# Bias tiles in two DMAs of 64 and 10 rows, and another order of ScalarE's work within an attention turn

## The chip, the cores and the metric

The kernel runs on all 8 cores of one Trainium2 chip, one program on every core, each with its own slice of the tokens. The metric is the device time in microseconds (us) of the slowest core. Below, PE is TensorE, DVE is VectorE, ACT is ScalarE, POOL is GpSimd and SP is SyncE, whose queue issues nearly all DMAs here.

## The reference

One layer of a diffusion backbone is computed for 128 context tokens and 1024 latent tokens: a modulated norm, one input projection, neighbourhood attention (8 heads) beside an mLSTM (4 heads), an output projection, and a gated MLP. What matters here is the attention: a dense softmax over keys with an additive bias.

```python
def row_block(args):
    qr, kb, vb, br = args
    s_loc = jnp.einsum('bqhd,bkhd->bhqk', qr, kb).astype(jnp.float32) * scale + br[None]
    s_ctx = jnp.einsum('bqhd,bphd->bhqp', qr, k_ctx).astype(jnp.float32) * scale
    p = jax.nn.softmax(jnp.concatenate([s_loc, s_ctx], axis=-1), axis=-1).astype(v.dtype)
    return (jnp.einsum('bhqk,bkhd->bqhd', p[..., :n_loc], vb)
            + jnp.einsum('bhqp,bphd->bqhd', p[..., n_loc:], v_ctx))
```

On a core, the queries are 148 tokens of its own, and the keys are 768: 640 near tokens and 128 context tokens. The window and the learned position bias are put together into one table per core, of 8 heads x 148 queries x 768 keys, in which a key outside of the window has -1e30.

## The kernel before

The program has three stages, one after the other, with a barrier between them: `project` (modulation, norm, input projection), `mix` (mLSTM and attention) and `finish` (output projection, second norm, MLP). The weights come through all stages as one stream of slices of 128 x 512 floats. SP loads them in pairs (512 KB a DMA, line 214) into a ring, and a slot of the ring is loaded again once the slices in it were used.

The change lies in `mix`. Its attention is worked in 16 units (`UNITS`): unit n is head n // 2 and one half of the core's queries, `QT` = 74 rows. The work is a pipeline of turns: in turn n each engine does its part for several units, in an order that the code writes out.

- PE, turn n: the scores of unit n (`at_scores`, L1204 and L1205), the six transposes of the probabilities of unit n-2 (`at_turn`, L1215), the product with the values of unit n-3 (`at_values`, L1229). Ahead of the attention's first turns stand the last pieces of the mLSTM; `head_sums` (L1237) stands at the end of turn 3 and in turn 4.
- DVE, turn n: `add_bias` of unit n (L1387), which adds the bias tile to the scores and finds the row maximum in one instruction; the reciprocal of a sum (L1379); in turns 2 to 17 one product of the modulation with a weight slice (`mod_slice`, L1402 and L1405); in turns 10 to 18 the rounding of one slice of the output projection (L233), whose remainder POOL then works out (L242). In turns 4, 9 and 11 some work of the mLSTM is between these: `take_sums` (L1392), L1438 and L1441, and L1446.
- ACT, turn n: `take_head` of unit n-4 (L1311, from PSUM, scaled), `take_probs` of unit n-2 (L1305, copies the transposed probabilities from PSUM), `exps` of unit n (L1299, the exponentials with their sums).
- SP, turn n: the bias tile of unit n+3 (`load_bias`, L1116), then a pair of weight slices in every second turn (L214).

A bias tile is 74 rows of 768 floats, 222 KB. There are three buffers; the tile of unit n+3 can be issued once `add_bias` of unit n is done (semaphore `biased`), and `add_bias` waits until its tile has landed (`bias_in`, which a DMA raises by 16). `at_scores(n)` waits for `add_bias(n-2)`, since the scores have two PSUM buffers from there on. `at_values(n)` waits for `take_probs(n)` and for `take_head(n-2)`.

Of the kernel before, what the change touches and what calls it, by code (L numbers as in the profile page):

```python
# [58 lines left out]
QT = OWN // 2  # L59
# [957 lines left out]
UNITS = AH * 2  # L1017


def mix(nc, io, keep, w):  # L1020

    with ExitStack() as ctx:
        def sb(name, shape, dt=F32):
            return ctx.enter_context(nc.sbuf_tensor(name, shape, dt))

        def sem(name):
            return ctx.enter_context(nc.semaphore(name))
# [3 lines left out]
        k_ml, v_ml, q_ml, kT, v_at, qT, rows, w_cols = (keep[n] for n in ("k_ml", "v_ml", "q_ml", "kT", "v_at", "qT", "rows", "w_cols"))  # L1031
# [14 lines left out]
        bias = [sb(f"mx_bias{j}", [P, KEYS]) for j in range(3)]  # L1046
# [36 lines left out]
        bias_in = [sem(f"mx_bias_in{j}") for j in range(3)]  # L1083
# [20 lines left out]
        def bank(pair, n, width):  # L1104
            return big[pair][:, n % 2 * BLK:n % 2 * BLK + width]

        def score_bank(n):

            return (singles if n == 1 else big[n % 2])[0:QT, 0:KEYS]

        @block.sync
        def _(sp):
            def load_bias(n):
                if n >= 3:
                    sp.wait_ge(biased, n - 2)
                sp.dma_start(bias[n % 3][0:QT, :], io["bias"][n]).then_inc(bias_in[n % 3], 16)  # L1116

            sp.dma_start(causal[:, :, :, :], io["causal"]).then_inc(causal_in, 16)
            sp.dma_start(state[:, :, :, :], io["start"]).then_inc(start_in, 16)
            for n in range(3):  # L1120
                load_bias(n)
            sp.dma_start(io["new_k"], kT[:, :, 0:OWN]).then_inc(outs, 16)
            sp.dma_start(io["new_v"], v_at[:, 0:2, :]).then_inc(outs, 16)
            sp.dma_start(io["new_m"], keep["m_out"][:, :]).then_inc(outs, 16)
            ahead = PLACE["m", MOD_BLOCKS - 2, 0] + R
            w.load(sp, ahead // 2 * 2)
            sp.wait_ge(state_done, N)
            sp.dma_start(io["new_state"], state[:, :, :, :]).then_inc(outs, 16)
            for n in range(UNITS):
                if n + 3 < UNITS:  # L1130
                    load_bias(n + 3)
                w.load(sp, (ahead + sum(m < n for m in MOD_AT)) // 2 * 2)
            w.load(sp, (ahead + 2 * KT) // 2 * 2)
            sp.wait_ge(outs, 64)
# [130 lines left out]
        @block.scalar  # L1265
        def _(act):
            link = Links(act, act_link)

            def spread(n):
                act.wait_ge(bc_done, n + 1)  # L1270
                if n >= 3:
                    act.wait_ge(nd_read, n - 2)
                act.activation(bc[n % 3][:, :], bank(0, n, NR), ACT.Copy).then_inc(bc_read, 1)

            def weights(n):
                act.wait_ge(dm_done, n + 1)
                act.activation(dm[n % 2][:, :, :], dm[n % 2][:, :, :], ACT.Exp).then_inc(w_done, 1)

            def spread_n(n):

                act.wait_ge(state_done, n + 1)
                if n >= 2:
                    act.wait_ge(nd_done, n - 1)
                act.activation(n_rep[n % 2][:, :], ones[:, :], ACT.Identity, scale=state[:, n % 2, n // 2, MD:HD]).then_inc(n_done, 1)

            for t in range(2):
                act.wait_ge(turned, t + 1)
                act.activation(k_own[:, :, t, :], one[2 + t][:, :].rearrange("p (h n) -> p h n", h=MH), ACT.Copy).then_inc(turned_read, 1)
            spread(0)
            for n in range(N):  # L1290
                if n + 1 < N:
                    spread(n + 1)
                weights(n)
                spread_n(n)

            def exps(n):
                act.wait_ge(biased, n + 1)
                p = prob[n % 3][0:QT, :]
                act.activation(p, p, ACT.Exp, scale=-1.0, bias=low[0:QT, n:n + 1], accum_out=total[0:QT, n:n + 1]).then_inc(expd, 1)  # L1299

            def take_probs(n):
                act.wait_ge(turned_p, n + 1)
                if n >= 2:
                    act.wait_ge(summed, n - 1)
                act.activation(probT[n % 2], one[n % 2][:, 0:AT * QT].rearrange("p (t n) -> p t n", t=AT), ACT.Copy).then_inc(taken, 1)  # L1305

            def take_head(n):

                act.wait_ge(summed, n + 1)
                act.wait_ge(inverted, n + 1)  # L1310
                act.activation(heads[0:QT, n % 2, n // 2 * AD:(n // 2 + 1) * AD], one[2 + n % 2][0:QT, 0:AD], ACT.Identity, scale=total[0:QT, n:n + 1])\  # L1311
                   .then_inc(heads_taken, 1)

            for n in range(UNITS + 4):
                if n >= 4:
                    take_head(n - 4)
                if 2 <= n <= UNITS + 1:
                    take_probs(n - 2)
                if n < UNITS:
                    exps(n)  # L1320
                if n == 1:
                    act.wait_ge(both, 1)
                    act.activation(hsq, num[:, 0, :, :], ACT.Square).then_inc(h_sq, 1)
                if n == GATED - 2:
                    act.wait_ge(h_sum_read, 2)
                    link.wait(act.activation(den[:, 0, :, :], den[:, 0, :, :], ACT.Ln, scale=1.0 / MD, bias=keep["eps"][:, 0:1]))
                    act.activation(den[:, 0, :, :], den[:, 0, :, :], ACT.Exp, scale=-0.5).then_inc(h_rstd, 1)
                if n == GATED + 1:
                    act.wait_ge(h_out, 1)
                    act.activation(mixed[:, HP:, 0, :], num[:, 1, :, :], ACT.Copy).then_inc(ml_hi, 1)  # L1330
        @block.vector
        def _(dve):
# [48 lines left out]
            def add_bias(n):  # L1381

                dve.wait_ge(scored, n + 1)
                dve.wait_ge(bias_in[n % 3], 16 * (n // 3 + 1))
                if n >= 3:
                    dve.wait_ge(turned_p, n - 2)
                dve.tensor_tensor_reduce(prob[n % 3][0:QT, :], score_bank(n), bias[n % 3][0:QT, :], -1.0, 3e38, ALU.add, ALU.min,  # L1387
                                         low[0:QT, n:n + 1]).then_inc(biased, 1)
# [19 lines left out]
            for n in range(N):  # L1408
                log_weights(n)
                queries(n)  # L1410
                new_state(n)
                weigh(n)
                if n == N - 1:
                    add_bias(0)
                if n:
                    take(n - 1)
            add_bias(1)
            take(N - 1)

            for n in range(UNITS + 4):  # L1420
                if n == 4:
                    take_sums(0)
                if 2 <= n < UNITS:
                    add_bias(n)
                if n == 4:
                    take_sums(1)
                if 2 <= n <= UNITS + 1:
                    invert(n - 2)
                if n in MOD_AT:
                    mod_slice(MOD_AT.index(n))  # L1430
                if PRE_FROM <= n < PRE_FROM + S:
                    w.dve(dve, [PRE[n - PRE_FROM]])
                if n == 0:
                    dve.wait_ge(nd_read, N)
                    dve.tensor_tensor(num[:, 0, :, :], num[:, 0, :, :], num[:, 1, :, :], ALU.add).then_inc(both, 1)
                if n == GATED:
                    dve.wait_ge(h_rstd, 1)
                    link.wait(dve.tensor_tensor(num[:, 0, :, :], num[:, 0, :, :], den[:, 0, :, :], ALU.mult))  # L1438
                    for h in range(MH):
                        g = COLS["ml_gain"].start + h  # L1440
                        op = dve.scalar_tensor_tensor(out=num[:, 1, h, :], in0=num[:, 0, h, :], scalar=cols[:, g:g + 1], in1=keep["o_gate"][:, h, :],  # L1441
                                                      op0=ALU.mult, op1=ALU.mult)
                    op.then_inc(h_out, 1)
                if n == GATED + 2:
                    dve.wait_ge(ml_hi, 1)
                    dve.tensor_tensor(mixed[:, HP:, 1, :], num[:, 1, :, :], mixed[:, HP:, 0, :].bitcast(F32), ALU.subtract)  # L1446
# [531 lines left out]
```

## Time and profile before

| What | Value |
|---|---|
| median of 3 runs | 535.76 us (534.29 to 536.6) |
| profiled execution, its own time | 534.23 us |
| span of its slowest core (core 1) | 532.4 us |
| spans of the other cores | 526.2 to 530.9 us |
| busy on core 1: PE, DVE, ACT, POOL | 89%, 71%, 48%, 16% of the span |
| mean granted clock of PE, by core | 0.948 to 0.958 |

A span runs from the first to the last instruction of a core; the execution's own time lies 1.8 us above it. A busy share over the whole span is a mean over stages that have different limits; the attention's turns lie between about 286 and 365 us. Idle time in the views is put down to what ended it; "issue" there means that the profile shows no instruction that ended it. A granted clock of 1.00 is 2.4 GHz, 0.50 is 1.2 GHz.

### The profile page before, as it was taken

How to read it: one execution, taken by the hardware profiler on the slowest of the kernel's cores; microseconds unless marked ns; L12 is line 12 of the kernel's file. 1: busy time of each engine (PE TensorE's matmuls, PEld its weight loads, DVE VectorE, ACT ScalarE, POOL GpSimd, SP SyncE). 2: the span in 40 equal slices, each digit the busy share in tenths (PEclk: the TensorE clock that was granted, in tenths of full speed). 3: DMA queues.
4: the chain of work that ended last, by engine and by line, in shares of the span. 5: the costliest groups of instructions: out<-in, count | busy, mean ns of one | idle time of the engine just before them, and what ended most of it. 6: DMA issues, size and time to landing. Idle time of an engine off the chain costs nothing. (4 is left out here: it accounts for less than half of the span.)

```text
span 532.4 us, 7961 instructions; the slowest of 8 cores (526.2 to 532.4 us)
## 1 busy us (share of the span) xinstructions
PE 471.5 (89%) x2881; PEld 396.8 (75%) x2881; DVE 377.0 (71%) x722; ACT 255.8 (48%) x490; POOL 83.6 (16%) x57
## 2 busy tenths in 40 slices
PE   0859999999999999999999756756989999999997
PEld 0214688888889988887886534456989999998997
DVE  2449798766989737502998424653779999999993
ACT  2645341550037724313324332332668888888760
POOL 0023150000001021203420000433000323232200
PEclk9998899999999999999999987766979999999999
DMA  8998749043749914402201223235929877777741
GB/s 230 324 271 257 230 128 333 34 142 99 235 158 269 343 63 158 159 0 72 104 2 71 84 85 115 83 93 185 338 92 300 291 236 251 225 245 233 218 176 47
DMA packets 26184, 92.90 MB, mean 174 GB/s; under 512 B 2836, under 2 KB 3732, under 8 KB 25632
## 3 DMA queue, kind: packets, MB, share of 16 engines
q1 hardware_dynamic: 25264, 90.41, 52.0%
q10 hardware_dynamic: 720, 1.45, 1.1%
q0 software_dynamic: 160, 0.52, 0.3%
q8 instruction: 23, 0.38, 0.3%
q14 instruction: 17, 0.14, 0.1%
HBM read 90.41 MB, written 1.96 MB: 173 GB/s over the span
## 5 line engine op out<-in xcount | busy, mean ns | idle before, releaser
L242 DVE TENSOR_TENSOR low_slices<-raw_slices,high_slices 128x512 fp32r<-128x512 f32 x89 | 57.6, 697 | 8.5 <-ACT high_slices L235 8.3
L235 ACT ACTIVATE high_slices<-raw_slices 128x512 fp32r<-128x512 f32 x94 | 54.6, 624 | 8.7 <-PE pj_unit L269 4.0
L813 DVE SCALAR_TENSOR_TENSOR pj_mod_acc<-raw_slices,keep_csilu,pj_mod_acc 128x512 f32<-128x512 f32 x56 | 42.1, 751 | 11.4 <-DMA raw_slices<-in_stream 5.5
L269 PE MATMUL fi_acc<-fi_h,more_high_slices 128*128 128x296 f32 x172 | 45.5, 353 | 2.1 <-DVE fi_h L1719 2.1
L269 PE MATMUL fi_acc<-fi_h,high_slices 128*128 128x296 f32 x180 | 45.1, 340 | 0.0
L1534 POOL TENSOR_TENSOR fi_g<-fi_gx,fi_g 128x296 fp32r<-128x296 f32 x11 | 25.7, 2337 | 110.9 <-ACT fi_g L1663 110.9
L266 PE MATMUL fi_acc<-fi_h,low_slices 128*128 128x148 f32 x180 | 41.4, 235 | 1.5 <-DVE low_slices L242 1.5
L242 DVE TENSOR_TENSOR more_low_slices<-raw_slices,more_high_slices 128x512 fp32r<-128x512 f32 x59 | 37.2, 684 | 6.5 <-ACT more_high_slices L235 3.8
L242 POOL TENSOR_TENSOR low_slices<-raw_slices,high_slices 128x512 fp32r<-128x512 f32 x14 | 24.0, 1721 | 113.4 <-DVE high_slices L233 76.5
L266 PE MATMUL fi_acc<-fi_h,more_low_slices 128*128 128x148 f32 x172 | 40.4, 240 | 0.7 <-DVE more_low_slices L242 0.7
L266 PEld LDWEIGHTS fi_acc<-fi_h,low_slices 128*128 128x128 f32 x180 | 34.1, 191 | 2.2 <-DVE low_slices L242 2.2
L235 ACT ACTIVATE more_high_slices<-raw_slices 128x512 fp32r<-128x512 f32 x59 | 32.7, 619 | 5.4 <-DMA raw_slices<-in_stream 5.4
L269 PEld LDWEIGHTS fi_acc<-fi_h,more_high_slices 128*128 128x128 f32 x172 | 33.6, 198 | 2.2 <-issue 2.2
L1299 ACT ACTIVATE mx_prob<-mx_prob,mx_low 74x768 f32<-74x768 f32 x16 | 15.0, 935 | 42.1 <-DVE mx_low L1387 42.1
L266 PEld LDWEIGHTS fi_acc<-fi_h,more_low_slices 128*128 128x128 f32 x172 | 34.2, 201 | 0.9 <-DVE more_low_slices L242 0.9
L269 PEld LDWEIGHTS fi_acc<-fi_h,high_slices 128*128 128x128 f32 x180 | 33.5, 188 | 0.0
L1387 DVE CUSTOM_DVE_ANT_0 mx_prob<-mx_big,mx_bias 74x768 f32<-74x768 f32 x15 | 14.3, 952 | 24.3 <-issue 18.6
L1204 PE MATMUL mx_big<-keysT,keep_qT 128*74 128x512 f32 x30 | 17.9, 682 | 14.0 <-DVE mx_low L1387 13.2
L1343 DVE SCALAR_TENSOR_TENSOR mx_dm<-mx_bc,keep_w_cols,mx_causal 128x148 f32<-128x148 f32 x16 | 10.5, 696 | 25.6 <-DMA mx_causal<-in_causal 25.6
L269 PE MATMUL fi_acc<-fi_g,more_high_slices 128*128 128x296 f32 x104 | 26.4, 340 | 0.0
L266 PE MATMUL fi_acc<-fi_g,more_low_slices 128*128 128x148 f32 x104 | 23.9, 233 | 0.7 <-DVE more_low_slices L242 0.7
L1229 PE MATMUL mx_singles<-values,mx_kw 128*74 128x64 f32 x192 | 20.0, 271 | 3.8 <-DVE mx_den L1392 2.6
(308 smaller groups left out, 1308.8 us busy)
## 6 DMA issues: line engine op xcount, KB each, us to landing
raw_slices<-in_stream SPq DMA_DIRECT2D x129, 512.0 KB, 5.7
more_raw_slices<-in_stream SPq DMA_DIRECT2D x22, 512.0 KB, 5.7
tokens<-in_xT SPq DMA_DIRECT2D x4, 1024.0 KB, 12.9
mx_bias<-in_bias SPq DMA_DIRECT2D x16, 222.0 KB
fi_x<-in_x_own SPq DMA_DIRECT2D x1, 592.0 KB, 5.0
mx_state<-in_start SPq DMA_DIRECT2D x1, 516.0 KB, 4.6
out_new_state<-mx_state SPq DMA_DIRECT2D x1, 516.0 KB
out_new_v<-values SPq DMA_DIRECT2D x1, 512.0 KB
```

The source lines that it names most:

```text
L235: eng.activation(self.parts(i)[0], raw, ACT.Copy).then_inc(self.hi_act, 1)
L242: eng.tensor_tensor(lo, self.raw_at(PLACE["w", i]), hi.bitcast(F32), ALU.subtract)\
L266: low = lambda: pe.matmul(out[:, 0:n], a[1], b[:, 0, :], start=False, stop=False)
L269: mm = pe.matmul(out, a[0], b, start=first, stop=last)
L813: dve.scalar_tensor_tensor(out=to, in0=raw, scalar=csilu[:, k:k + 1], in1=to, op0=ALU.mult, op1=ALU.add).then_inc(w.mod_used, 1)
L1204: pe.matmul(out[:, 0:BLK], q, kT[:, h // 2, 0:BLK], start=True, stop=True)
L1229: mm = pe.matmul(one[2 + n % 2][0:QT, 0:AD], probT[n % 2][:, t, :], v_at[:, t, h * AD:(h + 1) * AD], start=(t == 0), stop=(t == AT - 1))
L1299: act.activation(p, p, ACT.Exp, scale=-1.0, bias=low[0:QT, n:n + 1], accum_out=total[0:QT, n:n + 1]).then_inc(expd, 1)
L1343: op = dve.scalar_tensor_tensor(out=dm[n % 2][:, t, :], in0=bc[n % 3][:, 0:OWN], scalar=a, in1=causal[:, n % 2, t, :], op0=ALU.add, op1=AL ...
L1387: dve.tensor_tensor_reduce(prob[n % 3][0:QT, :], score_bank(n), bias[n % 3][0:QT, :], -1.0, 3e38, ALU.add, ALU.min, low[0:QT, n:n + 1]).th ...
L1534: pool.tensor_tensor(g[:, 2 * b:2 * b + 2, 1, :], gx[b % 2][:, :, :], g[:, 2 * b:2 * b + 2, 0, :].bitcast(F32), ALU.subtract).then_inc(g_l ...
```

## The change

The bias tile of a unit comes in two DMAs, of rows 0 to 63 and of rows 64 to 73, both on the same semaphore, so that `add_bias` waits for 32 more per tile in place of 16. On ACT a turn now has the exponentials first, `take_probs` second and `take_head` last. What each instruction computes and which semaphores it waits for are the same otherwise.

```diff
             def load_bias(n):
                 if n >= 3:
                     sp.wait_ge(biased, n - 2)
-                sp.dma_start(bias[n % 3][0:QT, :], io["bias"][n]).then_inc(bias_in[n % 3], 16)
+                for rows in (slice(0, QT // 16 * 16), slice(QT // 16 * 16, QT)):
+                    sp.dma_start(bias[n % 3][rows, :], io["bias"][n][rows, :]).then_inc(bias_in[n % 3], 16)
...
             for n in range(UNITS + 4):
+                if n < UNITS:
+                    exps(n)
+                if 2 <= n <= UNITS + 1:
+                    take_probs(n - 2)
                 if n >= 4:
                     take_head(n - 4)
-                if 2 <= n <= UNITS + 1:
-                    take_probs(n - 2)
-                if n < UNITS:
-                    exps(n)
...
-                dve.wait_ge(bias_in[n % 3], 16 * (n // 3 + 1))
+                dve.wait_ge(bias_in[n % 3], 32 * (n // 3 + 1))
```

ACT at the start of the attention, before: the first two exponentials, the squares of the mLSTM, then turns 2 and 3, each with the copy (`mx_kw`) ahead of the exponentials (`mx_prob`).

```order
L1299 ACTIVATE mx_prob1,mx_total<-mx_prob1,mx_low 74x768 [waits mx_biased]
L1323 ACTIVATE mx_den<-mx_num 128x592 [waits mx_both]
L1305 ACTIVATE mx_kw0<-mx_singles 128x6x74 [waits mx_turned_p]
L1299 ACTIVATE mx_prob2,mx_total<-mx_prob2,mx_low 74x768 [waits mx_biased]
L1305 ACTIVATE mx_kw1<-mx_singles 128x6x74 [waits mx_turned_p]
L1299 ACTIVATE mx_prob0,mx_total<-mx_prob0,mx_low 74x768 [waits mx_biased]
```

The same place with the change; the lines of this file have a number that is higher by one.

```order
L1300 ACTIVATE mx_prob1,mx_total<-mx_prob1,mx_low 74x768 [waits mx_biased]
L1324 ACTIVATE mx_den<-mx_num 128x592 [waits mx_both]
L1300 ACTIVATE mx_prob2,mx_total<-mx_prob2,mx_low 74x768 [waits mx_biased]
L1306 ACTIVATE mx_kw0<-mx_singles 128x6x74 [waits mx_turned_p]
L1300 ACTIVATE mx_prob0,mx_total<-mx_prob0,mx_low 74x768 [waits mx_biased]
L1306 ACTIVATE mx_kw1<-mx_singles 128x6x74 [waits mx_turned_p]
```

The copy of unit 0 now stands behind the exponentials of unit 2, the copy of unit 1 behind those of unit 3, and so on through all turns.

SP in turns 4 to 6, before: the tiles of units 7, 8 and 9 (`mx_bias1`, `mx_bias2`, `mx_bias0`) and two pairs of weight slices.

```order
L1116 DMA mx_bias1<-in_bias 74x768 [waits mx_biased]
L214 DMA raw_slices<-in_stream 128x1024 [waits mod_used]
L1116 DMA mx_bias2<-in_bias 74x768 [waits mx_biased]
L1116 DMA mx_bias0<-in_bias 74x768 [waits mx_biased]
L214 DMA raw_slices<-in_stream 128x1024 [waits mod_used]
```

The same turns with the change.

```order
L1117 DMA mx_bias1<-in_bias 64x768 [waits mx_biased]
L1117 DMA mx_bias1<-in_bias 10x768
L214 DMA raw_slices<-in_stream 128x1024 [waits mod_used]
L1117 DMA mx_bias2<-in_bias 64x768 [waits mx_biased]
L1117 DMA mx_bias2<-in_bias 10x768
L1117 DMA mx_bias0<-in_bias 64x768 [waits mx_biased]
L1117 DMA mx_bias0<-in_bias 10x768
L214 DMA raw_slices<-in_stream 128x1024 [waits mod_used]
```

Each tile is two issues on SP's queue where it was one, and each pair of weight slices stands behind one issue more per turn; the waits ahead of them are those of before.

## Rows read from the trace of the kernel before

**Rows 1.** Waits, 286 to 365 us: engine, line, releaser, us, times, longest.

```profile
ACT mx_prob L1299 <- DVE mx_low L1387: 41.1, 13, 4.9
DVE mx_prob L1387 <- issue: 18.6, 8, 5.0
```

**Rows 2.** Stretches: length, busy PE, PEld, DVE, ACT, POOL, clock, DMA share, GB/s.

```profile
302.00:307.00 5.00, 4.28 (x36) 2.90 (x35) 1.69 (x4) 1.79 (x5) 0.00 (x0) 1.00 0.13 49
...
312.00:316.00 4.00, 1.01 (x12) 0.88 (x12) 0.73 (x1) 0.61 (x2) 0.00 (x0) 0.82 0.14 54
316.00:320.00 4.00, 3.71 (x13) 2.12 (x14) 1.14 (x5) 1.65 (x4) 0.00 (x0) 0.50 0.26 71
```

**Rows 3.** DMA view of 316 to 317 us, then L214's issues, 286 to 366 us.

```profile
DMA packets 16, 0.05 MB, mean 49 GB/s; under 512 B 0, under 2 KB 0, under 8 KB 16
...
L214 SPq DMA_DIRECT2D raw_slices<-in_stream x10: 327/380/2252, 295.7 to 365.6; - x10
...
DMA to landing us min/median/max: 3.5/12.1/16.1
```

**Rows 4.** Timeline, `add_bias` and one tile's issue: start, us, engine, instruction, [idle before].

```profile
294.39 0.95 DVE L1387 CUSTOM_DVE_ANT_0 mx_prob<-mx_big,mx_bias 74x768 f32<-74x768 f32 x1 [2.47 <-issue]
...
304.01 0.95 DVE L1387 CUSTOM_DVE_ANT_0 mx_prob<-mx_big,mx_bias 74x768 f32<-74x768 f32 x1 [2.83 <-PE mx_big L1205]
...
308.55 0.95 DVE L1387 CUSTOM_DVE_ANT_0 mx_prob<-mx_big,mx_bias 74x768 f32<-74x768 f32 x1 [2.86 <-issue]
...
309.54 0.23 SPq L1116 DMA_DIRECT2D mx_bias<-in_bias  x1
...
326.27 0.95 DVE L1387 CUSTOM_DVE_ANT_0 mx_prob<-mx_big,mx_bias 74x768 f32<-74x768 f32 x1 [2.83 <-issue]
```

**Rows 5.** DMAs of the whole span: L214's landing, and an output of a tile's size.

```profile
DMA to landing us min/median/max: 3.3/5.7/20.6
...
out_y<-fi_y SPq DMA_DIRECT2D x1, 222.0 KB, 2.2
```

**Rows 6.** Timeline of PE, turns 4 to 6: scores, and one product with values.

```profile
290.98 1.02 PE L1204 MATMUL mx_big<-keysT,keep_qT 128*74 128x512 f32 x2
...
296.69 1.03 PE L1204 MATMUL mx_big<-keysT,keep_qT 128*74 128x512 f32 x2
...
299.18 1.03 PE L1204 MATMUL mx_big<-keysT,keep_qT 128*74 128x512 f32 x2
...
300.86 0.95 PE L1229 MATMUL mx_singles<-values,mx_kw 128*74 128x64 f32 x12
```

**Rows 7.** Timeline of ACT, turn 2.

```profile
289.00 0.52 ACT L1305 ACTIVATE mx_kw<-mx_singles 128x444 f32<-128x444 f32 x1
289.42 0.92 ACT L1299 ACTIVATE mx_prob<-mx_prob,mx_low 74x768 f32<-74x768 f32 x1
```

**Rows 8.** Instruction groups of ACT, 286 to 365 us: busy, mean ns, idle before.

```profile
L1311 ACT ACTIVATE keep_heads<-mx_singles,mx_total 74x64 f32<-74x64 f32 x16 | 4.8, 297 | 2.7 <-PE mx_singles L1229 2.7
```

**Rows 9.** Timeline of DVE, turns 9 and 13.

```profile
319.82 0.95 DVE L1387 CUSTOM_DVE_ANT_0 mx_prob<-mx_big,mx_bias 74x768 f32<-74x768 f32 x1 [2.86 <-PE mx_big L1205]
...
322.22 1.22 DVE L1441 SCALAR_TENSOR_TENSOR mx_num<-mx_num,keep_cols,keep_o_gate 128x148 f32<-128x148 f32 x4
...
343.54 0.95 DVE L1387 CUSTOM_DVE_ANT_0 mx_prob<-mx_big,mx_bias 74x768 f32<-74x768 f32 x1
...
344.49 1.56 DVE L1405 SCALAR_TENSOR_TENSOR keep_o_gate<-raw_slices,keep_csilu,keep_o_gate 128x512 f32<-128x512 f32 x1
...
345.98 0.41 DVE L233 CAST high_slices<-raw_slices 128x512 fp32r<-128x512 f32 x1
```

**Rows 10.** Timeline, from the last `add_bias` to the first issue of `finish`.

```profile
354.45 0.95 DVE L1387 CUSTOM_DVE_ANT_0 mx_prob<-mx_big,mx_bias 74x768 f32<-74x768 f32 x1
...
357.37 7.00 POOL L242 TENSOR_TENSOR low_slices<-raw_slices,high_slices 128x512 fp32r<-128x512 f32 x4 [0.96 <-DVE high_slices L233]
...
364.69 0.34 SPq L1523 DMA_DIRECT2D fi_x<-in_x_own  x1
```

## The prediction

> **What bounds the kernel now.** I read the waits of the attention's stretch first. ACT stands idle 41.1 us for `add_bias` (its output `mx_low`), and `add_bias` itself stands 18.6 us for nothing that the profile names ("issue") [rows 1]. So the next view is the timeline of `add_bias` (L1387). Its starts are 4.54 us apart where no weight slices come between (304.01, 308.55), each after some 2.8 us of idle [rows 4]. One of these waits is put down to PE, to the scores of unit 6. But those scores started in turn 6, at 299.18 [rows 6], 4.8 us before `add_bias` did, and a whole turn of PE takes 2.5; so this wait too was for the tile. The tile of unit 10 is issued at 309.54 and `add_bias(10)` runs at 326.27 [rows 4]: 16.7 us from issue to use, with at most two other tiles in flight.
>
> Why a tile of 222 KB takes so long is in the DMA view. Between 302 and 307 us only bias tiles move, and the DMA engines are busy 0.13 of the time, at 49 GB/s [rows 2]. 0.13 is 2 of 16 engines. In 316 to 317 us there are 16 packets with 0.05 MB [rows 3], which is 3 KB a packet, one row of the tile. The 74 rows at 16 in a us take 4.6 us: that is the 4.54 us between two `add_bias`. So two DMA engines, full all the time, set the pace of the attention, while 14 stand nearly idle. The weight slices, spread over all 16, have their last part behind the tiles on these two: they land after 12.1 us (median) here [rows 3], against 5.7 over the whole span [rows 5].
>
> The Trainium skill, in "DMA: Bandwidth & Descriptors" (section "Why a DMA increments its semaphore by 16 and not by 1"), says that a DMA of this kind runs on the largest number of engines up to 16 that divides its slowest dimension. For 74 rows that is 2, and the trace agrees (0.13); for 64 rows it would be 16 and for 10 rows 10. The same page, in "Rules for kernel authors", advises against cutting a transfer into two partition halves, as they serialize on the same engines; by that rule the time would stay as it is. It takes both halves to be spread already, which the 0.13 here denies, and so I give it little weight; it stands among the rivals.
>
> **The split of the tile.** It removes the two full engines as the pace, if 64 rows go over 16 engines: four packets for each engine, and at most one more from the 10 rows. At the rate above (16 packets in a us on two engines, so 8 on one) five packets take 0.63 us in place of 4.6. From issue to landing I take 3.5 us. The bounds are 2.2 us (an output of the same 222 KB) and 5.7 us (a weight pair of more than twice the bytes) [rows 5]. Either end is hidden: a tile is issued when `add_bias(n)` ends and is used three turns later, 7 us or more. What is added is 16 further issues on SP, 13 of them in the turns, at 0.23 us [rows 4] to 0.33 us (the fastest issue of a weight pair [rows 3]): about 0.3 us a turn, beside an SP that only waits. A wait for 32 in place of 16 costs nothing more. Nothing stands behind `add_bias` that waited before for something else.
>
> **What is late next.** With the tiles there in time, a turn is as long as its slowest engine.
>
> PE: the scores of turns 5 and 6 start at 296.69 and 299.18 [rows 6], back to back: 2.49 us a turn, at a granted clock that is 1.00 just after, too [rows 2]. The product with the values starts 1.68 us into the turn (300.86 against 299.18), and of this the scores take some 1.45 (an estimate; the transposes have the rest).
>
> DVE: until turn 9 less than PE. Turn 9 has the mLSTM's scaling and lasts from 319.82 to 323.44 (322.22 + 1.22), 3.6 us [rows 9]. From turn 10 on a turn holds `add_bias`, a product that takes 1.56 us while POOL works, and a rounding: 343.54 to 346.39, 2.85 us [rows 9]. Turn 10 (shorter first product) and turn 11 (one more subtraction) lie about 0.8 below and above; I leave them at 2.85.
>
> **ScalarE's order.** It removes and adds no instruction, so its cost is in what is queued behind what. (1) In turn 2 the copy of unit 0 ran at 289.00 and the exponentials of unit 2 behind it until 290.34 (289.42 + 0.92), with the reading of their sum after that [rows 7]. With the exponentials first, and hardly earlier, the copy starts at about 290.3: 1.3 us later. PE's product for unit 0, the head sums behind it and the scores of unit 4 follow, from 290.98 [rows 6] to 292.3. (2) In the turns after, unit n-2's copy and unit n-4's head wait for the exponentials of n. Counted from the scores' start: 1.45 scores, 1.03 `add_bias` with its reading, 1.1 exponentials with the sum, 0.52 copy, 0.25 until the head is taken (0.297 long, partly overlapped by the next [rows 8]): 4.35 us, and some 0.1 of semaphores. PE would want them at 2.49 + 1.68 = 4.17. So about 0.3 us in two turns: I take 2.6 us a turn rather than 2.49. In the old order PE would not wait here. Before the change this part is hidden under the tiles, and costs nothing.
>
> **The sum.** Scores of unit 4 at 292.3, so `add_bias(4)` at 293.8, where it was at 294.39 [rows 4]: 0.6 earlier. What hangs on it moves along: the scores of unit 5 from 296.69 to 296.1, `add_bias(5)` to 297.6. Turns 5 to 8 are PE's: 4 x 2.6 = 10.4, to 308.0. Turn 9: 3.6, to 311.6. Turns 10 to 14: 5 x 2.85 = 14.25, so `add_bias(15)` at 325.9. It was at 354.45 [rows 10]: 28.5 us earlier. The tail from there to the start of `finish` (354.45 to 364.69) ends in POOL's last four remainders (357.37 + 7.00) [rows 10], which the change leaves as they are, so its 10.2 us stay. `finish` finds the same ring filled to the same place, so I let it move as a whole. Off comes 0.1 us a turn for semaphore hops that I did not count, and 0.4 for what I rounded: 1.4. Left is a gain of 27.1 us. The profiled execution took 534.23 us and would take 507.1; the median of the runs shown lies 1.5 above it, and gives 535.76 - 27.1 = **508.7 us**.
>
> Can the weight slices follow? A pair is issued in turn n behind `add_bias(n)` and two tile issues, and rounded in turn n+2 behind that turn's `add_bias` and product: two turns of 2.85 and some 0.7, 6.4 us of room. They land after 3.3 at best and 5.7 in the median, once no tile holds two engines [rows 5]. That just holds.
>
> **The rivals.**
> 1. The weight slices are the bound. For: only 0.7 us to spare, and landing times up to 20.6 [rows 5]. Against: the long ones here stand behind tiles. With 9 us each of the three pairs of turns 8 to 12 holds DVE for 2.6 us: 7.8 off the gain, 516.5 us. Chance 0.08.
> 2. The clock. In 316 to 320 the granted clock was 0.50, half of 2.4 GHz, after PE had been busy for 1.01 of the 4 us before [rows 2]. If PE ran at 1.2 GHz through turns 9 to 14, a turn would be PE's, 2 x 2.49 = 4.98 us in place of 2.85: 6 x 2.13 = 12.8 off the gain, 521.5 us. Against: between 302 and 307 PE was busy for 4.28 of 5 us at 1.00, and the new turns keep it about as busy. Chance 0.07.
> 3. The split spreads nothing: the pieces use two engines again, or cutting makes no difference to bytes on the same engines. Then the turns stay at 4.54 and more, the order of ACT is hidden beneath them, and the time is 535.8 us. Against: only bias tiles show the 0.13. Chance 0.05.
> 4. Slower: SP's issues. A weight pair's issue takes 0.33 us at best, but up to 2.25 in this stretch [rows 3]. If every issue took 2.25, a turn would hold two of them for a tile and half a one for a pair: 5.6 us on SP, just the mean turn of before (304.01 to 354.45 in nine turns [rows 4, 10]). That is the point from which it decides; at 2.5 us an issue the turn is 6.25, and ten turns cost 6.5 us more: 542 us. Against: the tiles' issues take 0.23 even now, and the slow ones stand behind full engines. Chance 0.03.
>
> **How the numbers follow.** The forecast has 0.77, its own range 503 to 514: from two turns' worth of gain more (the old pace of the first turns, and DVE's product at its faster speed) to half of rival 1 or 2. The range to hold 8 in 10 takes in rival 1: 503 to 518. Faster by over 0.5% (about what a measurement of this kernel can tell from no change) are the forecast and rivals 1 and 2, 0.92; within 0.5% is rival 3, 0.05; slower is rival 4, 0.03.
>
> **What would show it.** Right: in the stretches of the attention with no weight pair, the DMA share is no longer a flat 0.13 but short peaks; `add_bias` has no "issue" idle, and is 2.5 to 2.9 us apart; the weight pairs land within 6 us; the copies of ACT stand behind the exponentials and PE waits for them by 0.1 to 0.3 us in turns 5 to 8; DVE is without gaps from turn 10 on, and `finish` starts near 337.5 on the same core. Wrong: idle of `add_bias` that ends in a DMA; roundings (L233) that wait for weight pairs again (rival 1); a clock well below 1.00 in turns 9 to 14 (rival 2); SP's issues longer than 1 us (rival 4); or a `finish` that takes back part of the gain, since I let it move untouched.

## The result and the profile after

The changed kernel takes 505.62 us (median of 4 runs, 504.08 to 505.96) against 535.41 us for the kernel before (4 runs): a ratio of 0.9437, with a 95% interval of 0.9422 to 0.9452. The forecast was 508.7 us, with 503 to 518 as its range. The profiled execution took 504.08 us, with a span of 502.3 us on its slowest core, which is core 2 here.

The waits of the attention's stretch (284 to 338 us), as in [rows 1]:

```profile
ACT mx_prob L1300 <- DVE mx_low L1388: 15.0, 12, 2.6
DVE mx_prob L1388 <- PE mx_big L1206: 8.0, 10, 1.7
...
PE mx_singles L1230 <- ACT keep_heads L1312: 1.9, 3, 1.1
...
DVE high_slices L233 <- DMA raw_slices<-in_stream: 1.3, 1, 1.3
```

The 18.6 us of "issue" ahead of `add_bias` are gone. What is left there ends with PE's scores, and ACT waits 15.0 us for `add_bias` in place of 41.1. The third line is new: PE waits for heads on ACT. One stretch, which answers to the first of [rows 2] (length, busy PE, PEld, DVE, ACT, POOL, clock, DMA share, GB/s):

```profile
302.00:307.00 5.00, 5.00 (x46) 3.49 (x45) 3.28 (x8) 3.99 (x11) 0.00 (x0) 1.00 0.70 193
```

In this stretch PE is busy all of the time at a clock of 1.00, and the DMA share is 0.70 where it lay at 0.13. `add_bias` of units 5, 6, 7, 9 and 15 in the timeline of DVE (start, us, engine, instruction, idle before), against [rows 4]:

```profile
297.81 0.95 DVE L1388 CUSTOM_DVE_ANT_0 mx_prob<-mx_big,mx_bias 74x768 f32<-74x768 f32 x1 [1.75 <-PE mx_big L1206]
...
300.29 0.95 DVE L1388 CUSTOM_DVE_ANT_0 mx_prob<-mx_big,mx_bias 74x768 f32<-74x768 f32 x1 [0.79 <-PE mx_big L1206]
...
302.92 0.95 DVE L1388 CUSTOM_DVE_ANT_0 mx_prob<-mx_big,mx_bias 74x768 f32<-74x768 f32 x1 [0.95 <-PE mx_big L1206]
...
308.04 0.95 DVE L1388 CUSTOM_DVE_ANT_0 mx_prob<-mx_big,mx_bias 74x768 f32<-74x768 f32 x1 [0.95 <-PE mx_big L1206]
...
324.29 0.95 DVE L1388 CUSTOM_DVE_ANT_0 mx_prob<-mx_big,mx_bias 74x768 f32<-74x768 f32 x1 [0.46 <-PE mx_big L1206]
```

The starts from unit 5 to unit 9 are 2.48 and 2.64 us apart in turn, where they were 4.54. SP's issues of the weight pairs from 286 to 333.5 us, their landing, and the issues of the tiles (min, median and max in ns):

```profile
L214 SPq DMA_DIRECT2D raw_slices<-in_stream x8: 327/352/352, 296.1 to 328.2; - x8
...
DMA to landing us min/median/max: 3.6/4.2/4.7
...
L1117 SPq DMA_DIRECT2D mx_bias<-in_bias x32: 471/512/564, 247.0 to 318.2; - x32
```

A weight pair lands after 4.2 us (median) where it took 12.1 [rows 3], and no issue takes more than 0.56 us.

**Where the time went.** The comparison of spans mixes in that the cores reach the attention at different times. So for each kernel of this study I measured one stretch on all eight cores: from the start of `add_bias(0)` to the first issue of `finish`. The rest is nearly the same everywhere: from there to the end of the span the medians of all kernels lie between 166.8 and 167.8 us. Some executions are slower as a whole, with cores at a lower clock, and the ratios leave them out; of e5 two executions remain, and in its profiled one, which is such a slower one, four cores began the attention 18 us late, with the same stretch on all eight.

| Kernel | Ratio to before (95%) | Stretch, median of 8 cores (range), us |
|---|---|---|
| before | 1 | 80.8 (80.3 to 83.0) |
| the change | 0.9437 (0.9422 to 0.9452) | 51.7 (51.4 to 53.4) |
| a0, the change again | 0.9428 (0.9404 to 0.9452) | 53.0 (51.7 to 53.9) |
| e1, split alone | 0.9428 (0.9408 to 0.9448) | 51.0 (50.8 to 51.4) |
| e2, order alone | 0.9998 (0.998 to 1.0017) | 82.9 (80.8 to 84.4) |
| e3, 62 and 12 rows | 0.9837 (0.9817 to 0.9856) | 74.6 (72.9 to 75.6) |
| e4, one DMA of 80 rows | 0.94 (0.9384 to 0.9416) | 50.8 (50.7 to 50.9) |
| e5, three tiles in all | 0.94 (0.9377 to 0.9422) | 50.8 (50.7 to 50.8) |
| v1, split and short tail | 0.9388 (0.9369 to 0.9407) | 50.1 (49.5 to 51.0) |
| v2, both and short tail | 0.943 (0.9404 to 0.9456) | 50.5 (50.5 to 52.4) |
| e6, new order from turn 10 | 0.9404 (0.9385 to 0.9424) | 51.6 (50.2 to 52.0) |
| v3, e6 and short tail | 0.9394 (0.9377 to 0.9411) | 50.2 (49.0 to 51.1) |

Nearly all of the change's gain is in this stretch: 80.78 - 51.74 = 29.0 us, of 29.8 between the medians of the runs.

### The profile page after: what moved, and what is told of

It reads as the page before. It is cut to its first block and busy times, and to the rows that moved or that the text cites. A ratio compares the mean times of both kernels' runs of the same rounds, so it can differ in the third digit from the quotient of the medians.

```text
span 502.3 us, 7977 instructions; the slowest of 8 cores (498.4 to 502.3 us)
## 1 busy us (share of the span) xinstructions
PE 462.9 (92%) x2881; PEld 391.4 (78%) x2881; DVE 371.9 (74%) x722; ACT 255.1 (51%) x490; POOL 82.6 (16%) x57
## 5 line engine op out<-in xcount | busy, mean ns | idle before, releaser
L242 DVE TENSOR_TENSOR low_slices<-raw_slices,high_slices 128x512 fp32r<-128x512 f32 x89 | 57.4, 694 | 8.9 <-ACT high_slices L235 8.5
L242 DVE TENSOR_TENSOR more_low_slices<-raw_slices,more_high_slices 128x512 fp32r<-128x512 f32 x59 | 37.2, 684 | 7.7 <-ACT more_high_slices L235 4.1
L242 POOL TENSOR_TENSOR low_slices<-raw_slices,high_slices 128x512 fp32r<-128x512 f32 x14 | 22.4, 1610 | 83.8 <-DVE high_slices L233 46.7
L1344 DVE SCALAR_TENSOR_TENSOR mx_dm<-mx_bc,keep_w_cols,mx_causal 128x148 f32<-128x148 f32 x16 | 9.1, 605 | 25.3 <-DMA mx_causal<-in_causal 25.3
L510 PE MATMUL pj_two<-pj_scratch,keep_ones 128*128 128x512 f32 x16 | 9.7, 750 | 14.7 <-DVE pj_scratch L819 14.7
L275 PE MATMUL pj_rows<-high_slices,pj_h_near 128*128 128x512 f32 x56 | 22.4, 400 | 0.0
L275 PE MATMUL pj_two<-high_slices,pj_h_near 128*128 128x512 f32 x56 | 22.0, 392 | 0.1
```

The costliest lines, as they stand in the source:

```text
L242: eng.tensor_tensor(lo, self.raw_at(PLACE["w", i]), hi.bitcast(F32), ALU.subtract)\
L275: pe.matmul(out, a[0], b[0], start=first, stop=False)
L510: mm = pe.matmul(two[:, at], ones[:, :], sq_sum[j % 2][:, at], start=(j == 0), stop=(j == KT // 2 - 1))
L1344: op = dve.scalar_tensor_tensor(out=dm[n % 2][:, t, :], in0=bc[n % 3][:, 0:OWN], scalar=a, in1=causal[:, n % 2, t, :], op0=ALU.add, op1=AL ...
```

## The experiments

**The change once more**, as a yardstick beside the others.

> The changed kernel once more, beside the others of this call: 505.6 us, as the second yardstick for what follows.

It took 504.93 us, with a ratio of 0.9428.

**e1: the split alone.** ACT's turn in its old order:

```diff
+                if n >= 4:
+                    take_head(n - 4)
+                if 2 <= n <= UNITS + 1:
+                    take_probs(n - 2)
                 if n < UNITS:
                     exps(n)
-                if 2 <= n <= UNITS + 1:
-                    take_probs(n - 2)
-                if n >= 4:
-                    take_head(n - 4)
```

> The tiles in two DMAs, ScalarE's turn in its old order. Theory A (the order costs): the copy of unit 0 is no longer behind the exponentials of unit 2 (1.2 us of PE in turn 3), and PE no longer waits for heads (1.9 us in three waits with the new order): about 2 us faster than both edits together, 503.6 us, and the scores are 2.48 us apart in every turn that PE bounds. Theory B (the order is neutral, since the slower turns 4 and 9 take the time back): 505.6 us. Theory C (the order pays once the tiles are in time): 506.5 us or more.

505.25 us, a ratio of 0.9428: the split brings the whole gain, and no run tells the two orders apart by the time of the whole kernel (theory B in the number). The stretch is more exact: 51.0 us against 51.7 and 53.0. The part of theory A on turns 2 to 9 holds: `add_bias(9)` starts 24.5 us after `add_bias(0)` (281.75 to 306.27, core 0), with the change 26.0 (282.01 to 308.04), and all of the turns 5 to 9 are 2.48 us apart. From turn 11 on part of that is lost again. In the timeline of e1 (core 0) the product (L1406) and POOL's remainder (L242) of turn 11 lie on each other:

```profile
311.64 1.73 POOL L242 TENSOR_TENSOR low_slices<-raw_slices,high_slices 128x512 fp32r<-128x512 f32 x1 [39.10 <-DVE high_slices L233]
...
312.43 1.49 DVE L1406 SCALAR_TENSOR_TENSOR keep_o_gate<-raw_slices,keep_csilu,keep_o_gate 128x512 f32<-128x512 f32 x1
```

With the change (core 2) those of turns 12 and 13 do not:

```profile
318.79 1.28 POOL L242 TENSOR_TENSOR low_slices<-raw_slices,high_slices 128x512 fp32r<-128x512 f32 x1 [1.40 <-DVE high_slices L233]
...
319.17 0.95 DVE L1388 CUSTOM_DVE_ANT_0 mx_prob<-mx_big,mx_bias 74x768 f32<-74x768 f32 x1 [0.46 <-PE mx_big L1206]
...
320.13 0.73 DVE L1406 SCALAR_TENSOR_TENSOR keep_o_gate<-raw_slices,keep_csilu,keep_o_gate 128x512 f32<-128x512 f32 x1
```

Here DVE has waited 0.46 us for PE, the remainder runs beside `add_bias` and ends at 320.07, just before the product. Then the two take 1.28 and 0.73 us, in e1 1.73 and 1.49. The Trainium skill, in "SBUF — State Buffer" (section "SBUF: two separate sides"), tells of a port pair that GpSimd shares with such instructions of VectorE as read two inputs from SBUF, and that only one of them holds at a time, the one that starts first; the product reads two, `add_bias` one, as its scores are in PSUM. The rows agree with it in which pair is slowed. They do not show that the first is left alone: the remainder of e1 started 0.79 us ahead of the product, and by its record took longer, too.

**e2: the order alone**, with the tile in one DMA of 74 rows.

> ScalarE's new order alone, each tile one DMA of 74 rows. Theory A (two full DMA engines pace the turns, and the order is hidden beneath): no change against before, 535.4 us within 0.5%, add_bias 4.5 us apart where no weight pair comes between, DMA share 0.13. Theory C (the order pays by itself): 533 us or less.

535.77 us, a ratio of 0.9998: no change, theory A. The pace is the old one (two neighbouring `add_bias`, and a stretch in which only tiles move, core 7):

```profile
304.84 0.95 DVE L1387 CUSTOM_DVE_ANT_0 mx_prob<-mx_big,mx_bias 74x768 f32<-74x768 f32 x1 [2.35 <-issue]
...
309.39 0.95 DVE L1387 CUSTOM_DVE_ANT_0 mx_prob<-mx_big,mx_bias 74x768 f32<-74x768 f32 x1 [2.86 <-issue]
...
300.00:305.00 5.00, 5.00 (x44) 3.67 (x43) 1.84 (x5) 1.65 (x4) 0.00 (x0) 0.89 0.13 51
```

4.55 us apart, a DMA share of 0.13. As long as the tile sets the pace, what ACT does first is hidden.

**e3: cut, but badly.** In e3, e4 and e5 ACT's turn has its old order, and the edits are shown against e1.

```diff
-                for rows in (slice(0, QT // 16 * 16), slice(QT // 16 * 16, QT)):
+                for rows in (slice(0, 62), slice(62, QT)):
```

> Two DMAs per tile as in the change, but of 62 and 12 rows, ScalarE's order the old one. Theory A (a DMA runs on the largest number of engines up to 16 that divides its rows): 62 rows go on 2 engines, 31 packets each and one of the 12, so a tile takes 32/37 of its old time, 3.9 us in place of 4.54: the time falls by 6 to 8 us only, to 528 or 529 us, and the DMA share stays near 0.13 while 62 rows move. Theory B (two smaller DMAs in flight are what helps, however they are cut): as with 64 and 10, 503 to 506 us.

527.16 us, a ratio of 0.9837, which is 8.6 us off where 6 to 8 were expected: theory A, and theory B falls. Two neighbouring `add_bias` with no weight pair between are 4.01 us apart (3.9 expected), and while the tile's larger piece moves there are again 16 packets in a us (timeline of DVE and DMA view of 318 to 319 us, core 6):

```profile
312.85 0.95 DVE L1388 CUSTOM_DVE_ANT_0 mx_prob<-mx_big,mx_bias 74x768 f32<-74x768 f32 x1 [3.98 <-issue]
...
316.86 0.95 DVE L1388 CUSTOM_DVE_ANT_0 mx_prob<-mx_big,mx_bias 74x768 f32<-74x768 f32 x1 [2.32 <-PE mx_big L1206]
...
DMA packets 16, 0.05 MB, mean 49 GB/s; under 512 B 0, under 2 KB 0, under 8 KB 16
```

Cutting a tile is worth nothing by itself; it matters over how many engines the larger piece goes. The waits differ in their releaser, as before. The one put down to PE is the tile's, too: the scores had ended 0.15 us before, where `add_bias` starts 0.04 us behind them when PE sets it (the change, core 2).

**e4: not cut at all.**

```diff
-                for rows in (slice(0, QT // 16 * 16), slice(QT // 16 * 16, QT)):
-                    sp.dma_start(bias[n % 3][rows, :], io["bias"][n][rows, :]).then_inc(bias_in[n % 3], 16)
+                flat, first = io["bias"].rearrange("u q k -> (u q) k"), min(n * QT, UNITS * QT - 80)
+                sp.dma_start(bias[n % 3][0:80, :], flat[first:first + 80, :]).then_inc(bias_in[n % 3], 16)
...
-                dve.wait_ge(bias_in[n % 3], 32 * (n // 3 + 1))
+                dve.wait_ge(bias_in[n % 3], 16 * (n // 3 + 1))
```

> One DMA per tile again, but of 80 rows: the 74 of the unit and six more behind them, which nothing reads (for the last unit the 80 rows that end with the table, so that its bias rows are shifted by six). ScalarE's order is the old one. Theory A (a DMA runs on the largest number of engines up to 16 that divides its rows; 80 rows go on 16): as fast as two DMAs of 64 and 10, 505.2 us within 1 us. Theory B (it takes two DMAs in flight per tile): as before, 535 us.

503.78 us, a ratio of 0.94, and the stretch is 50.8 us on all cores: theory A. One DMA with six rows too many does what two do. (The bias rows of the last unit are shifted by six here, so its result is not that of the reference; a kernel for use would need six rows more in the table.) The issues and the landing of these tiles:

```profile
L1117 SPq DMA_DIRECT2D mx_bias<-in_bias x16: 312/312/426, 247.3 to 316.4; - x16
...
DMA to landing us min/median/max: 2.6/3.1/8.9
```

A tile that took 16.7 us from issue to use [rows 4] lands after 3.1 (median).

**e5: what the tiles still cost.**

```diff
-                if n + 3 < UNITS:
-                    load_bias(n + 3)
                 w.load(sp, (ahead + sum(m < n for m in MOD_AT)) // 2 * 2)
...
-                dve.wait_ge(bias_in[n % 3], 32 * (n // 3 + 1))
+                dve.wait_ge(bias_in[n % 3], 32)
```

> The split with the old order, but the turns load no tile: units 3 to 15 use the first three tiles again (their bias is that of another unit). What the tiles still cost after the change is what this takes off 505.2 us. Theory A (they are hidden): 504.5 to 505.5 us. Rival (they still hold up the weight slices, which share all 16 engines with them): 503 us or less, with the roundings of slices 2 and 8 no longer waiting for their pair.

This kernel adds a wrong bias from unit 3 on; it serves for the time alone. The ratio is 0.94 (0.9377 to 0.9422) and the stretch 50.75 us, against 50.99 with the split tiles and 50.76 with tiles of 80 rows. So the 13 tiles of the turns cost 0.2 us in all when split, and nothing that shows as one DMA of 80 rows: hidden, theory A.

**v1 and v2: the tail.** GpSimd's last four remainders end the stage in every kernel so far. With the change:

```profile
326.39 7.01 POOL L242 TENSOR_TENSOR low_slices<-raw_slices,high_slices 128x512 fp32r<-128x512 f32 x4 [1.20 <-DVE high_slices L233]
```

They end at 333.40, and `finish` starts at 333.71.

DVE takes two of them, in the kernel with the old order (v1) and in the changed one (v2):

```diff
 def low_on_pool(i):
-    return OUT_AT <= i < SPLIT_LATE or i % 2 == 1 and i < GATE_N + KT
+    return OUT_AT <= i < SPLIT_LATE - 2 or i % 2 == 1 and i < GATE_N + KT
```

> The split with the old order, and VectorE instead of GpSimd works out the remainders of the last two prepared slices. The tail of the attention's stage ends in four remainders of 1.75 us each on GpSimd, while VectorE stands idle. Theory A (the tail is on the path): the stage ends some 2.2 us earlier, after the rounding of slice 8 and one remainder of 0.7 us, and the time is 503 us. Rival (finish takes it back, since its first weight pairs are late anyway): 505 us.

> The same shorter tail on the changed kernel, with ScalarE's new order: theory A 503 us, rival 505 us. Between this and the old order I expect no difference that can be measured: the new order costs 1.5 us in turns 2 to 9 and gets most of it back from turn 11 on.

v1 took 502.91 us, a ratio of 0.9388; the time from `add_bias(15)` to the first issue of `finish` went from 10.2 to 9.0 us (medians over the cores). v2 took 504.81 us, 0.943, and this time went from 9.5 to 8.2. So the tail is on the path, with 1.2 us in place of the 2.2 expected. By the time of the whole kernel v2 cannot be told from the change; only the stretch shows it. What is missing is in VectorE's own rows (v1, core 0, the rounding of slice 8):

```profile
330.07 1.48 DVE L233 CAST high_slices<-raw_slices 128x512 fp32r<-128x512 f32 x1
```

Beside GpSimd's second remainder this takes 1.48 us, where a rounding alone takes 0.41, and VectorE's own remainder just before it takes 1.64 us, where its last one, alone, takes 0.69. It does not wait for its weight pair on any core of v1. The "1.75 us each" of the expectation was a mean: with the change (core 2) the four remainders take 3.17, 1.26, 1.44 and 1.26 us, the first of them while VectorE is still at two products and two roundings. v1 was run once more:

> The old order with the short tail again, beside these two: stretch 50.1 us, time 503 us.

502.16 us, a ratio of 0.9391 (0.9368 to 0.9414), stretch 50.3 us. v1 has the lowest ratios of the study, some 0.5% ahead of the change; the intervals do not overlap with that of the change in its first measurement and overlap a little with a0's. That it is better than v3 or e6 below is not shown, as those intervals lie across its own.

**e6 and v3: each order where it is better?**

```diff
+                if n < 10 and n >= 4:
+                    take_head(n - 4)
+                if n < 10 and n >= 2:
+                    take_probs(n - 2)
                 if n < UNITS:
                     exps(n)
-                if 2 <= n <= UNITS + 1:
+                if 10 <= n <= UNITS + 1:
                     take_probs(n - 2)
-                if n >= 4:
+                if n >= 10:
                     take_head(n - 4)
```

> The split, with ScalarE's old order in turns 2 to 9 and the new one from turn 10 on. Theory A (the new order costs PE 1.2 us in turn 3 and some 0.15 us a turn, and pays from turn 11 on, since the pauses keep GpSimd's remainder and VectorE's product apart): the stretch from add_bias(0) to the start of finish is 49.5 to 50.3 us, below both the old order (51.0) and the new one (51.7 to 53); the products in turns 11 to 15 take 0.73 us and the remainders 1.28. Rival (that the products were short with the new order has another cause, such as where the weight pairs land): 51 us, products of 1.5 us. By the time of the whole kernel these are 504 and 505 us, hardly to be told apart; the stretch decides.

> The same order, with VectorE working out the remainders of the last two prepared slices. Theory A: the stretch is 48.5 to 49.2 us, the time 502 us. Rival: as with the old order and the short tail, 50.1 us and 503 us.

e6 took 502.89 us (0.9404) and v3 502.84 us (0.9394). The stretch refutes the simple form of theory A and bears out the rivals: 51.6 us in the median for e6, and 50.2 for v3 (two of v3's cores, in the short form described below, reach 49.0). Of e6's cores only core 0 shows what was expected, 50.2 us, with a product of 0.73 to 0.75 us from turn 12 on; the other seven have a long form of these turns, with products of 1.5 us and more. On each of these it begins where the weight pair of slice 2 comes late by 0.23 to 0.85 us (on core 5, with 0.23, that of slice 0 had been late by 0.67 before). So on core 5 (timeline of DVE, turns 12 and 13):

```profile
317.98 0.43 DVE L233 CAST high_slices<-raw_slices 128x512 fp32r<-128x512 f32 x1 [0.23 <-DMA raw_slices<-in_stream]
...
319.27 1.55 DVE L1410 SCALAR_TENSOR_TENSOR keep_o_gate<-raw_slices,keep_csilu,keep_o_gate 128x512 f32<-128x512 f32 x1
```

The rounding waits 0.23 us, DVE has no pause ahead of the next `add_bias`, and from there each product falls on a remainder. So the turns from 11 on have two forms, and the new order does not choose one: it only makes the pause that the short form needs. The change itself shows both (stretches of 51.4 to 51.8 and of 52.9 to 53.4 us): on its core 3, one of the long ones, slice 2 waits 0.85 us for its pair, on cores 0, 2 and 5, of the short ones, it does not wait. Over the 24 cores of the change, a0 and v2 the line is sharp: slice 2 waits 0.52 to 1.26 us on the eleven long ones, and 0 to 0.40 on the thirteen short ones. With the old order (e1, e4, e5, and v1 twice) all 40 cores have the long form, also those on which it does not wait. That the late pair tips a core over is read from these rows; no run moved the pair alone. In e4 and e5 no core has slice 2 late; whether tiles of 80 rows with the new order would keep all cores in the short form was not run.

## Why the prediction was right, and where its terms were off

**The bound.** The forecast's first step, the tile on two engines as the pace of the attention, holds: e2 keeps it, with the order changed; e3 moves it in proportion to the packets on each of the two engines (4.01 us between two `add_bias`, with 32 packets in place of 37); e4 and e5 lift it. The rule on the number of engines, quoted there from the Trainium skill ("DMA: Bandwidth & Descriptors"), agrees with all of them. The other rule of the Trainium skill quoted there, not to cut a transfer in two halves, had no hold on this tile, as was said: the change takes 505.62 us, not 535.41.

**The split.** The landing of 3.5 us was near (3.1 in e4), and that either bound is hidden is shown by e5. The price of an issue on SP was mis-sized: 0.47 us and more for each piece (median 0.51), where 0.23 to 0.33 was taken from a tile on two engines and a weight pair. That is 1.0 us a turn for two pieces, not 0.5 to 0.7. SP waits most of the time in any case, so it cost at most the 0.2 us by which e1's stretch lies above those of e4 and e5. Rival 4 needed 2.25 an issue.

**The turns.** The profile of the change (core 2) against the forecast's steps:

| Step | Forecast, us | Measured, us |
|---|---|---|
| `add_bias(4)` to `add_bias(5)` | 3.8 | 3.81 |
| `add_bias(5)` to `add_bias(9)`, PE | 10.4 | 10.23 |
| `add_bias(9)` to `add_bias(10)`, DVE | 3.6 | 3.54 |
| `add_bias(10)` to `add_bias(15)` | 14.25 | 12.71 |
| `add_bias(15)` to `finish` | 10.2 | 9.42 |
| taken off for hops and rounding | 1.4 | |

The step that failed is the fourth: DVE was to set the turns from 10 on, with 2.85 us and no gap. On this core PE set them, and `add_bias` shows 0.44 to 0.61 us of idle from turn 12 on. The product takes 0.73 us, not 1.56, since the remainder beside it now ends before it starts. I had taken the duration of an instruction from a row in which it stood beside another, as if it belonged to the instruction. The tail is shorter for the same reason. (The far end of the range, 503, did allow for "DVE's product at its faster speed".) On cores in the long form the step holds better: 2.7 to 2.9 us a turn from turn 12 on. With the allowance of 1.4, which had no place, these make 1.54 + 0.82 + 0.2 + 1.4 = 4.0 us. Against them stand two small ones: `add_bias(4)` came 0.2 later than forecast (294.00 for 293.8), and `finish` took 0.9 more on this core than on the slowest of before (168.6 against 167.7). That leaves 2.9, and the forecast lay 3.0 above: 507.1 for the profiled execution, which took 504.08.

**ScalarE's order.** That it costs in turns 2 to 9 was right, and its size near: 1.3 + 4 x 0.11 = 1.7 us forecast, 26.0 - 24.5 = 1.5 measured. What I did not see is that the same pause keeps POOL and DVE apart later and so gives back a part. In sum the order costs 0.8 to 2 us of the stretch (0.3 to 0.4 with the short tail, v2 against v1), at or below what the time of the whole kernel can tell.

**The rivals.** The weight pairs land after 3.6 to 4.7 us on this core, not 9, and the room that I gave them was as tight as I said: on other cores one of them is late by up to 0.85 us, which costs little by itself and more by the form of the turns behind it. In the tail slice 8's rounding waits 1.3 us for its pair, while GpSimd is still at the remainders before it. The clock stays at 1.00 through the turns (286 to 327 us), with PE busy for two thirds or more of each 5 or 6 us; and the split does spread. None of the three came true. `finish` took nothing back in the median of the cores (167.6 us in both).

## What to carry to other kernels

Where an engine waits for nothing that the profile names, look at the DMA share while only that transfer moves: a flat share of a simple fraction (0.13, 2 of 16) says that the transfer sits on a few engines, and a few rows more or a cut at a multiple of 16 frees it, along with whatever queues behind it. Cut by the number of engines that each piece gets, not for the sake of cutting. Once such a bound is lifted, durations from the old profile hold for instructions that stand alone; for two engines that slow each other, the new order in time decides.

## What the runs showed of the hardware that I had not expected

- How long an issue takes on SP does not go by its bytes: 0.23 us for 74 rows [rows 4] and for 62 (e3), 0.31 for most of the pieces of 12 rows (e3) and for 80 rows in one DMA (e4), 0.35 for a pair of weight slices, but 0.47 and 0.51 for the pieces of 64 and of 10 rows. Why these two cost more than the whole of 80 rows stays open.
- Behind tiles on two engines the issuer is held up: weight pairs took up to 2.25 us to issue there [rows 3], and at most 0.35 in the turns of the change.
- VectorE and GpSimd slow each other both ways, and the same instructions then stay in one of two rhythms for turns on end: a product and a remainder take 0.73 and 1.28 us apart, 1.5 and 1.73 together when the remainder starts first. In the tail of the change (core 2) a product starts 0.09 us ahead of a remainder: it keeps its 0.73 us, and the remainder takes 3.17.
